# Moving a final norm from ahead of the index sums into the pair loop, and selection rounds forward

### What is the reference?

```python
# end of the first block
return rms_norm(x, final_norm)
# second block: the sparse attention's choice of keys
logits = jnp.einsum('bqhd,bsd->bqhs', qib, k_idx)
score = jnp.einsum('bqh,bqhs->bqs', wb * idx_scale, jax.nn.relu(logits))
score = jnp.where(key_pos <= tq, score, -jnp.inf)
_, sel = lax.top_k(score, k_top)          # k_top = 128
# and its residual, which is the first block's final norm
x = x + gt1[:, None] * rms_norm_2(o, g_post_mix)
```

### Which lines change?

The eight final norms, and VectorE's wait for their factor, leave the place between the natural tiles and stand in steps 32 to 39 of the pair loop, one in each. Ahead of the first rotated query (`rotate2(3, ...)`) VectorE does all 16 rounds of the first tile instead of 9, and after the four index sums it does 0, 3, 2 and 1 rounds instead of 2, 2, 1 and 1. All later calls are as they were, so the 48 rounds are used up seven earlier in the pair loop.

```diff
         natural_out(0)
-        dve.wait_ge(f_kept, 1)
-        for m in range(2):
-            final_norm(m)
         natural_out(1)
-        for m in range(2, 5):
-            final_norm(m)
-        for m in range(5, NC):
-            final_norm(m)
         dve.wait_ge(f_inv, 1)
...
         step(dve.memset(v_diag[:], 0.0))
-        select(9)
+        select(ROUNDS)
         for i in range(4):
             rotate2(3 + i, qn[:, i])
             index_sum(2 + i)
-            select((2, 2, 1, 1)[i])
+            select((0, 3, 2, 1)[i])
         rotate2(7, kc[:, 0:T])
...
             if 4 <= s < 32 and s % 4 < 3:
                 select(1)
+            if s == 32:
+                dve.wait_ge(f_kept, 1)
+            if 32 <= s < 32 + NC:
+                final_norm(s - 32)
```

### What does the profiler show before the change?

One profiled execution on the slowest core, in us unless ns is written; L12 is line 12 of the kernel. 1 busy time (PEld: TensorE's weight loads), 2 busy tenths in 40 slices (PEclk: granted clock), 3 DMA queues, 4 the chain that ended last, 5 costly groups with the idle time before them and its releaser, 6 DMA issues.

```text
span 1778.2 us, 24649 instructions
## 1 busy us (share of the span) xinstructions
PE 1750.7 (98%) x8682; PEld 1382.2 (78%) x8682; DVE 977.1 (55%) x1673; ACT 381.9 (21%) x836; POOL 1190.0 (67%) x1190
## 2 busy tenths in 40 slices
PE   8999999999999999999999999999899999999998
PEld 6888888887876788878888888878445778888887
DVE  4855345544665205465512556799883987116723
ACT  3111000012336311111100001444786111000001
POOL 4676767675665477757677668947563868767875
PEclk9999999999999999999999999999999999999999
DMA  9655465542331032465326533513010213323251
GB/s 354 214 186 183 143 195 187 174 154 66 95 83 46 24 95 95 142 195 189 124 89 213 189 115 98 116 58 111 14 36 1 80 63 103 111 95 95 94 144 69
DMA packets 247087, 215.07 MB, mean 121 GB/s; under 512 B 62881, under 2 KB 237406, under 8 KB 247006
## 3 DMA queue, kind: packets, MB, share of 16 engines
q1 hardware_dynamic: 214080, 211.18, 37.1%
q10 hardware_dynamic: 32926, 2.82, 1.3%
HBM read 209.72 MB, written 2.10 MB: 119 GB/s over the span
## 4 chain that ended last, share of the span: by engine, by line
PE 68%; POOL 14%; issue 9%; DVE 5%; DMA 2%; ACT 1%; SPq 0%; POOLq 0%; DVEq 0%; ACTq 0%
PE ps L800 18%; PE ps L801 18%; PE ps L802 18%; POOL w_lo L720 9%; POOL w_hi L715 2%; POOL w_hi L714 2%; PE ps L1180 2%; PE ps L1438 1%; PE ps L1407 1%; PE ps L1418 1%; DMA raw<-in_ffn_w_down 1%; PE ps L1201 1%; PE ps L1189 1%; DMA ada<-in_ada_w 1%; DVE score L2442 1%
## 5 line engine op out<-in xcount | busy, mean ns | idle before, releaser
L720 POOL TENSOR_TENSOR w_lo<-raw,w_hi 128x512 fp32r<-128x512 f32 (+5 forms) x572 | 731.7, 1309 | 11.7
L800 PE MATMUL ps<-h_hi,w_hi 128*128 128x512 f32 x1192 | 468.2, 393 | 1.8 <-DVE h_lo L2585 1.4
L801 PE MATMUL ps<-h_lo,w_hi 128*128 128x512 f32 x1192 | 464.9, 390 | 0.0
L802 PE MATMUL ps<-h_hi,w_lo 128*128 128x512 f32 x1192 | 464.9, 390 | 0.0
L712 POOL TENSOR_TENSOR w_hi<-raw,ones 128x8 fp32r<-128x8 f32 x143 | 33.4, 234 | 439.8 <-PE ps L802 374.9
L800 PEld LDWEIGHTS ps<-h_hi,w_hi 128*128 128x128 f32 x1192 | 224.1, 188 | 54.5 <-issue 5.9
L802 PEld LDWEIGHTS ps<-h_hi,w_lo 128*128 128x128 f32 x1192 | 224.1, 188 | 47.5
L801 PEld LDWEIGHTS ps<-h_lo,w_hi 128*128 128x128 f32 x1192 | 224.2, 188 | 45.9
L2055 DVE SCALAR_TENSOR_TENSOR ps<-ada,cT,ps 128x256 f32<-128x256 f32 x312 | 152.9, 490 | 11.0
L715 POOL TENSOR_SCALAR w_hi<-raw 128x1024 fp32r<-128x1024 f32 (+3 forms) x143 | 156.8, 1096 | 0.0
L714 POOL TENSOR_SCALAR w_hi<-raw 128x1016 fp32r<-128x1016 f32 (+3 forms) x143 | 139.3, 974 | 0.0
(11 more groups left out here) (422 smaller groups left out, 2644.7 us busy)
## 6 DMA issues: line engine op xcount, KB each, us to landing
ada<-in_ada_w SPq DMA_DIRECT2D x31, 1024.0 KB, 7.0
ada<-in_w_ada SPq DMA_DIRECT2D x24, 1024.0 KB, 7.1
raw<-in_ffn_w_gate SPq DMA_DIRECT2D x22, 1024.0 KB, 5.2
raw<-in_ffn_w_up SPq DMA_DIRECT2D x22, 1024.0 KB, 5.2
raw<-in_w_in SPq DMA_DIRECT2D x16, 1024.0 KB, 5.1
raw<-in_w_up SPq DMA_DIRECT2D x16, 1024.0 KB, 5.3
raw<-in_w_down SPq DMA_DIRECT2D x16, 1024.0 KB, 4.8
raw<-in_ffn_w_down SPq DMA_DIRECT2D x16, 768.0 KB, 4.5
```

Source lines behind the costliest of these rows:

```text
L720: last = pool.tensor_tensor(lo[:, c], src[:, c], hi[:, c].bitcast(F32), ALU.subtract)
L800: pe.matmul(o, wh, xh, start=start, stop=False)
L801: pe.matmul(o, wh, xl, start=False, stop=False)
L802: return pe.matmul(o, wl, xh, start=False, stop=stop)
```

### What were the times without the change?

| what | value |
|---|---|
| median of 3 runs | 1779.55 us (1779.53 to 1781.16) |
| profiled execution: time, span | 1779.98 us, 1778.2 us |
| TensorE busy, whole span | 1750.7 us (98%) |
| VectorE busy, GpSimd busy, whole span | 977.1 us (55%), 1190.0 us (67%) |
| 1155 to 1165 us: TensorE, VectorE, GpSimd busy of 10 us | 10.00, 9.31, 0.39 |
| 1175 to 1185 us | 9.61, 9.52, 6.75 |
| 1185 to 1195 us | 10.00, 9.55, 7.84 |
| 1215 to 1225 us | 9.62, 8.80, 9.92 |
| 1255 to 1270 us, of 15 us: TensorE, VectorE | 11.96, 12.10 |
| 1300 to 1315 us, of 15 us | 15.00, 14.51 |
| 1330 to 1345 us, of 15 us | 15.00, 7.93 |
| TensorE's index scores (L1331) waited for the relu (L1841) | 0.4 us, once |
| TensorE's products (L800) waited for GpSimd's split (L720), 1140 to 1420 us | 0.4 us, once |
| GpSimd's compression split (L712) waited for VectorE's sum (L2431) | 2.2 us, once |
| final norms (L2410) in the timeline | 2.79 us for two, 4.30 us for six |
| comparison that closes a tile's 16 rounds (L2445) | 0.29, 2.13 and 0.43 us for the three tiles |

### Faster or slower?

The edit hardly moved the run time (+0.29%).

The changed kernel took 1786.12 us (median of 9 executions, the fastest 1783.78), the kernel before 1779.8 us (9 executions): ratio 1.0029, 95% interval 1.002 to 1.0038, so about 5.2 us slower. One execution of 6141.99 us is left out of the ratio; the median of the other eight is 1785.5 us. The profiled execution has a span of 1784.8 us, 6.6 us more than before.

What follows compares the result with a forecast made beforehand. TensorE was taken as the limit, with VectorE just as full: 7.4 us lost at the compression, less about 0.8 us of easing and up to 0.8 us in the pair loop, gives about +5.8 us, 1785.4 us, range 1782.2 to 1788.2.

Steps and rivals of the forecast that it cites:

- VectorE has no slack ahead of the compression: 1145 to 1225 us: VectorE, 9.3 to 9.6 us busy of every 10, has no slack ahead of its sums; both 0.4 us TensorE waits lead to it.
- taking out the norms is worth about 1.1 us of 7: Up to 1164 us: the norms fill time VectorE would wait, so the mask ends near 1163.0 instead of 1164.07 us.
- the comparison that closes the first tile's rounds: Ahead of the first rotated query: VectorE's closing comparison adds 0.3 us to seven rounds of 0.98 us, 7.2 us together.
- the relu comes 6 us later: At TensorE's index scores: ScalarE's relu, which waits for VectorE's weighted sum, comes 6 us later.
- easing beside GpSimd: VectorE's slower accesses beside GpSimd (a sum 1.46 us there, 0.62 elsewhere) ease by about 0.8 us while GpSimd waits too.
- the strongest case for a faster kernel: VectorE loses all slow accesses (about 5 us, 1174 to 1198 us), pair loop gives back 3 us: 1778.9 us; over 0.2% faster, 0.06.
- the loss falls on GpSimd's split of the compression weights: Ahead of the last sum: 8.5 us more, less 1.1, puts 7.4 us on the compression tile, all TensorE's.
- the last sums and the compression would hold TensorE anyway: At the compression: 21 rounds instead of 14 ahead of the last sum delay TensorE 7.4 us, with the relu stall inside.
- the pair loop (the attention) gets back up to 0.8 us: In the pair loop: up to 0.8 us back, as its contended 2.13 us comparison moves out and its rounds end earlier.

### Why was the prediction right?

The prediction was about 5.8 us more: seven selection rounds of about 1 us each go ahead of work of VectorE that TensorE waits for, and the norms that leave free only about 1.1 us there.

**The main cause.** VectorE has no slack ahead of the compression (the products that shorten the rotated keys and the values block by block), and the seven rounds lengthen its queue there. In the changed kernel TensorE, at its index scores, waits 4.97 us instead of 0.39 us for ScalarE's relu, which hangs on VectorE's weighted sums, and then runs at the lower clock. With the final norms moved and the rounds left where they were the kernel took 1778.76 us (before: 1779.97 us in the same comparison, ratio 0.9992); with the rounds moved and the norms left in place it took 1786.17 us (ratio 1.0031). So the rounds make the loss, and the norms neither make it nor pay for it. VectorE was read as 9.3 to 9.6 us busy of every 10 from 1145 to 1225 us; that holds from 1155 to 1215 us, and at the two ends it was 7.50 and 8.80 us, which changes nothing here.

**That taking out the norms is worth about 1.1 us of 7: right.** They had filled time in which VectorE waits for the natural tiles. After the change it waits 1.08 and 2.88 us there, and the mask starts at 1162.69 instead of 1163.64 us (1.1 us earlier counted from the first index score). What was missed is that even this does not arrive: the comparison that closes the first tile's rounds, counted at 0.3 us, now begins when GpSimd's instruction has 1.25 us left, and takes 1.39 us. With the norms left in place and the rounds moved it began 0.16 us before the end of that instruction and took 0.31 us, and TensorE's wait was 4.97 us all the same.

**That the relu comes 6 us later: it came 4.74 us later (1184.29 against 1179.55).** Seven rounds add 6.9 us and the comparison 1.4; 0.95 comes off for the norms, and about 2.6 us off because the rotated query and the two sums behind it run after GpSimd's split and not beside it: 0.69, 0.41 and 0.62 us against 1.46, 1.45 and 1.46. This easing beside GpSimd was counted at 0.8 us for the whole stretch. Behind the relu it grows by another 2.7 us and is given back by the last rotated query and the last two sums, which fall beside the next split: the two sums took 3.48 us together, 1.60 before. So about 2.6 us is left over the stretch, about half of the 5 us that the strongest case for a faster kernel needed. The last sum ended at 1204.40 instead of 1198.33 us, 6.1 us later where 7.4 less 0.8 were reckoned. That this is so close is in part luck: 1.8 us too little easing was counted, and 1.1 us too little for the comparison.

**That the loss falls on GpSimd's split of the compression weights, 7.4 us that are all TensorE's with the wait for the relu inside them: the size held, the place did not.** The stall at the relu was the one that bound. The prediction had also read TensorE's wait of 0.4 us for GpSimd before the change as one for the compression weights. It was for the weight tile behind them: the split of the compression weights ended at 1207.56 us, 2.4 us ahead of the first product that uses it. TensorE lost 4.6 us of waiting and about 2.9 us more in the slower products behind it: the last index score came 7.6 us later, and 0.14 us of that stood there before the change acts. GpSimd's split of the compression weights ended 5.9 us later and that of the tile behind them 6.0 us later, and neither made TensorE wait any more. The clock's share of this stall was not reckoned with. From 1184.84 to about 1190.85 us the granted clock was at 0.50, which is 1.2 GHz of 2.4: an index score took 1.22 us instead of 0.69, and the products behind started 0.43 us apart instead of 0.23. The Trainium skill (TensorE: Matmul & The Clock Gate, Part 1) gives these two rates as the gate's two states, set by how busy TensorE has been recently. The trace agrees, with 0.50 right behind the idle 4.97 us and 1.00 after 1192 us.

**That the last sums and the compression would hold TensorE anyway: right in kind.** With nine rounds ahead of the rotated query and the others before the last sum, the relu came on time and TensorE waited 8.10 us at the compression instead, for the low part of the rotated key's blocks; 1787.44 us. The changed kernel has the two limits side by side: that low part ended at 1216.81 us, the first product of the compression started at 1217.45 us. Before the change they were 0.10 us apart, 1209.87 and 1209.97 us. First the two lines of before, then those of after:

```profile
1207.69 2.18 DVE L2467 TENSOR_TENSOR blk_lo<-blk,blk_hi 128x1088 fp32r<-128x1088 f32 x1
1209.97 0.30 PE L800 MATMUL ps<-ex_hi,blk_hi 128*66 128x128 f32 x1
```

```profile
1214.85 1.96 DVE L2467 TENSOR_TENSOR blk_lo<-blk,blk_hi 128x1088 fp32r<-128x1088 f32 x1
1217.45 0.22 PE L800 MATMUL ps<-ex_hi,blk_hi 128*66 128x128 f32 x1
```

Curing one of them alone brings next to nothing: had TensorE kept its clock, or not waited for the relu, it would by these times have stood at the compression until 1216.81 us, 0.64 us earlier than it started. One run shows the handover: with the rounds moved and the norms left in place the last index score came 38.2 us behind the first, 1.1 us less than in the changed kernel, and there TensorE did wait for the low part. It ended at 1218.13 us, and the compression's first product started at 1218.24 us behind a wait of 0.18 us. This is why the missing 2.9 us did not spoil the sum: VectorE's queue ran 6.9 us late up to there (1216.81 less 1209.87), close to the 6.6 us that were reckoned, and TensorE could not be earlier in any case.

**That the pair loop (the attention) gets back up to 0.8 us: about 0.2 us at most.** The compression's first product was 7.5 us late, the next transpose behind it 6.8 us (the wait for GpSimd, 0.4 us, has gone), the pair loop's first scores 6.8 us and its last value products 6.6 us. The 2.13 us comparison did leave the loop, but in the second 8 us behind the loop's first scores (1258.6 us, 1251.8 before) the granted clock was 0.79, against 1.00 before. The norms in the loop cost nothing: with only the norms moved TensorE was busy for all 25 us from 1325 to 1350 us with them there.

So the predicted +5.8 us met a measured +5.2 us by the ratio (3.6 to 6.8 us by its interval), while the two profiled spans differ by 6.6 us. The reckoning of VectorE's queue carried it, with errors that partly cancelled; the first place where TensorE would feel it, the clock behind the stall and the pair loop's gain were judged wrongly. That the lower clock has at most 0.64 us of its own in this is worked out from the two starts above; no run kept the clock up through the wait.

### What carries over to other kernels?

Before work is taken out of a queue to make room for other work, look at what its engine would do in that time: the 7 us of norms stood in a wait, so taking them out freed 1 us, while of the 8.5 us put in ahead of the last sum 6.1 us arrived there. When two engines run in step, count what is put ahead of each consumer, not only the last one; a stall that is moved from the first consumer comes back at the next, as the 8.10 us did. Work without a deadline belongs where the limiting engine does not wait for the one that does it, as in the later steps of the pair loop here.

### What did the runs show of the hardware that was not expected?

The same comparison of 128x256 on VectorE took between 0.29 and 1.40 us in the six kernels, and GpSimd's split ran beside it in all of them. What differed was how much of GpSimd's instruction was left when it began: 0.15 us before the change (0.29 us), 0.16 with only the rounds moved (0.31), 0.79 with nine rounds first and eight behind the third sum (0.94), 1.25 in the changed kernel (1.39). Each time it ended 0.14 or 0.15 us after that instruction. So it looks like a wait for the rest of that instruction and not like shared speed; no run shows the comparison away from GpSimd. The Trainium skill (SBUF — State Buffer, "Who interferes with whom") says that VectorE in a two-port mode, which a `tensor_scalar` can enter, blocks until GpSimd's whole instruction is done when that came first, and that an instruction with two SBUF inputs contends with a GpSimd instruction that reads SBUF. The trace agrees for both kinds, though it does not name the mode: the comparison as above, and the weighted sum with two SBUF tensors took 0.62 us alone and 1.46 us beside the split. The rounds themselves did not slow: 0.98 us beside the split and away from it.

Behind a wait of 4.97 us TensorE's products took about 2.9 us more than at full clock, so a stall of this length can be dearer than the trace's list of waits says, unless a later limit hides the difference, as here.
